# Attention entry of a two-block network: one PE permutation, one ScalarE table load and two weight conversions moved

## The edit

In each of the two layers of the first block the sums and the swap of the last query head are issued behind the third value tile instead of the first. ScalarE gets an explicit load of the table set that holds the exponential, behind the copies of the values. The two weight halves (slots 2 and 3 of the next stage) that were made between those copies and the first exponential are made behind the attention (in the first layer behind the context attention too).

```diff
@@ TensorE, block1: the value tiles @@
-                    if t == 0:
+                    if t == 2:
                         head_norm(l, KV_HEADS + HEADS - 1)
                     if t == 3:
                         last.then_inc(on(l, "v_mm"), 1)
@@ ScalarE, block1 @@
                     nc.scalar.activation(AR[:, V0 + 1024 * s:V0 + 1024 * s + n], ps(s, 0, n), ACT.Copy).then_inc(tile_free[s], 1)
-                for s in (2, 3):
-                    refill(l, "qkv", 2, s)
...
+                nc.scalar.preload_act_table_set("natural_log_exp_and_others")
                 act.drain()
                 heads("attn", 0, 4, 6)
                 if l == 0:
                     heads("attn_ctx", SEQ, 2, 2)
+                for s in (2, 3):
+                    refill(l, "qkv", 2, s)
                 act.dma_start(AR[:, POOLW:POOLW + 2048], pool_w[l]).then_inc(on(l, "pool_w"), 16)
```

## What the kernel has to compute

```python
def rms_norm(t, g):
    tf = t.astype(jnp.float32)
    ms = jnp.mean(jnp.square(tf), axis=-1, keepdims=True)
    return (tf * lax.rsqrt(ms + RMS_EPS)).astype(t.dtype) * g
...
    for l in range(DEPTH):
        ...
        zl = hl @ w_in[l] + b_in[l]
        q_l, k_l, v_l = qkv_heads(zl, q_gain[l], k_gain[l])   # rms_norm of every query and key head
        q_l = apply_rope(q_l, cos, sin)                       # rotation of pairs of channels
        k_l = apply_rope(k_l, cos, sin)
        ...
        attn_l = latent_attention(q_l, k_l, v_l, k_c, v_c)
...
    def block(qi):                                            # one of 4 blocks of 128 queries
        s = jnp.einsum('bqhgd,bkhd->bhgqk', qi, k_all, preferred_element_type=jnp.float32) * ATTN_SCALE
        p = jax.nn.softmax(s, axis=-1).astype(v_all.dtype)
        return jnp.einsum('bhgqk,bkhd->bqhgd', p, v_all)
```

## The kernel as it stood

| | us |
|---|---|
| median of 3 runs (lowest to highest) | 3275.13 (3275.01 to 3279.09) |
| profiled execution, its own time | 3278.87 |
| its span in the profile | 3277.1 |
| TensorE busy with matmuls | 3139.4 (96%) |
| VectorE busy | 1965.4 (60%) |
| ScalarE busy | 1138.8 (35%) |
| GpSimd busy | 847.7 (26%) |

### Profiler output for the unedited kernel

How to read it: one execution, slowest core, us unless ns; L and a number is a source line. 1 busy time by engine, 2 the same in 40 slices (tenths; PEclk the granted TensorE clock), 3 DMA queues, 4 the chain that set the end, 5 groups by cost and what they waited for, 6 DMA issues and landing times.

```text
span 3277.1 us, 43690 instructions
## 1 busy us (share of the span) xinstructions
PE 3139.4 (96%) x16074; PEld 2488.0 (76%) x16074; DVE 1965.4 (60%) x2691; ACT 1138.8 (35%) x1615; POOL 847.7 (26%) x332
## 2 busy tenths in 40 slices
PE   7999999999989999998999999999999998999998
PEld 4778777888878888886777677778886775777665
DVE  4887886654565253356888885584646835245433
ACT  3122254234232221123234435342224344443433
POOL 0001201233323332330021034434443321332312
PEclk9999999999999999999999999999999999999999
DMA  7441100112111122124531023222232221221211
GB/s 283 165 170 69 48 5 30 48 58 100 62 45 64 58 64 65 65 71 151 198 108 39 14 77 109 97 80 92 91 101 87 78 71 33 78 84 59 84 39 65
DMA packets 75308, 270.52 MB, mean 83 GB/s; under 512 B 8592, under 2 KB 9616, under 8 KB 74512
## 3 DMA queue, kind: packets, MB, share of 16 engines
q1 hardware_dynamic: 71376, 256.04, 23.3%
q10 hardware_dynamic: 3776, 12.32, 1.0%
HBM read 263.87 MB, written 4.46 MB: 82 GB/s over the span
## 4 chain that ended last, share of the span: by engine, by line
PE 82%; DVE 11%; DVEq 3%; ACT 2%; issue 2%; DMA 1%; SPq 0%; ACTq 0%
PE ps L551 49%; PE ps L857 11%; PE ps L517 4%; PE ps L667 2%; PE ps L790 2%; DVE arena L2082 1%; PE ps L688 1%; PE ps L655 1%; DVE x L2090 1%; PE ps L1077 1%; PE ps L770 1%; PE ps L600 1%; PE ps L1095 1%; PE ps L558 1%; PE ps L813 1%
## 5 line engine op out<-in xcount | busy, mean ns | idle before, releaser
L479 POOL TENSOR_TENSOR w_lo<-w_raw,w_hi 128x1024 fp32r<-128x1024 f32 x328 | 847.5, 2587 | 2393.0 <-ACT w_hi L1198 2392.9
L1198 ACT ACTIVATE w_hi<-w_raw 128x1024 fp32r<-128x1024 f32 x380 | 399.5, 1055 | 549.0 <-PE ps L551 299.2
L551 PE MATMUL ps<-act_hi,w_hi 128*128 128x512 f32 (+1 forms) x2608 | 552.3, 361 | 2.1 <-DVE x L1930 0.6
L551 PE MATMUL ps<-act_lo,w_hi 128*128 128x512 f32 (+1 forms) x2608 | 535.4, 354 | 0.0
L551 PE MATMUL ps<-act_hi,w_lo 128*128 128x512 f32 (+1 forms) x2608 | 534.7, 354 | 0.0
L551 PEld LDWEIGHTS ps<-act_hi,w_hi 128*128 128x128 f32 x2608 | 428.0, 188 | 119.8 <-issue 46.4
L551 PEld LDWEIGHTS ps<-act_hi,w_lo 128*128 128x128 f32 x2608 | 428.3, 188 | 71.9
L551 PEld LDWEIGHTS ps<-act_lo,w_hi 128*128 128x128 f32 x2608 | 428.1, 188 | 71.8 <-issue 0.5
L1930 DVE SCALAR_TENSOR_TENSOR x<-ps,mod,x 128x512 f32<-128x512 f32 x96 | 60.3, 658 | 290.6 <-PE ps L551 238.0
L2090 DVE SCALAR_TENSOR_TENSOR x<-arena,vec,x 128x512 f32<-128x512 f32 x336 | 230.5, 713 | 0.2 <-issue 0.2
L2082 DVE SCALAR_TENSOR_TENSOR arena<-arena,vec 128x783 f32<-128x783 f32 (+1 forms) x240 | 227.8, 949 | 0.0
(11 more groups left out here) (336 smaller groups left out, 4414.4 us busy)
## 6 DMA issues: line engine op xcount, KB each, us to landing
w_raw<-in_weights SPq DMA_DIRECT2D x380, 512.0 KB, 3.5
arena<-in_ada_w SPq DMA_DIRECT2D x75, 512.0 KB, 4.6
tmp<-in_ada_w SPq DMA_DIRECT2D x21, 512.0 KB, 5.1
x<-in_x SPq DMA_DIRECT2D x2, 1536.0 KB, 20.1
x<-in_x ACTq DMA_DIRECT2D x1, 3072.0 KB, 10.4
arena<-in_pool_w ACTq DMA_DIRECT2D x2, 1024.0 KB, 4.8
x_mid<-x ACTq DMA_DIRECT2D x1, 2048.0 KB, 7.5
x<-x_mid ACTq DMA_DIRECT2D x1, 2048.0 KB, 8.5
```

Source lines behind the costliest of these rows:

```text
L479: nc.gpsimd.tensor_tensor(WL[:, w], raw, WH[:, w].bitcast(f32), ALU.subtract).then_inc(units_split, 1)
L551: last = nc.tensor.matmul(ps(t, a, b), w[:, s * UNIT + k * P:s * UNIT + (k + 1) * P], act[:, k * TOK + a:k * TOK + b], start=(n == 0 and k ...
L1198: nc.scalar.activation(WH[:, s * UNIT:(s + 1) * UNIT], RAW[:, (s % 2) * UNIT:(s % 2 + 1) * UNIT], ACT.Copy).then_inc(hi_done, 1)
```

## Measured

Change in run time: -0.21%.

| | before | after |
|---|---|---|
| median of 20 runs each, same chips (us) | 3276.68 | 3271.27 |
| lowest to highest | 3272.55 to 3283.67 | 3268.43 to 3275.53 |
| profiled execution, its own time / span | 3278.87 / 3277.1 | 3271.29 / 3269.5 |

The ratio of the times is 0.9979, with a 95% interval of 0.9973 to 0.9985: faster by 0.21%, 4.9 to 8.8 us. Of the 3275.13 us that the prediction started from, that ratio makes 3268.3 us. The difference of the medians is 5.4 us.

The account below looks back on a forecast made before the run. TensorE was taken to bound the kernel on both sides of the attention. Gains of 6.0 us (swap) and 1.4 us per layer (entry) sum to 8.8 us of 3275.13, giving 3266.3 us, range 3263.8 to 3270.0 us.

Parts of the forecast that it names:

- The start: Both sides of the attention: TensorE bounds the kernel, without a gap through heads, values and the stage behind the attention.
- The swap: Last query head's swap, behind the third value tile: layer 0 needs 16.6 us, 6.0 us less; layer 1 gains nothing.
- The entry: First exponential, with two weight halves and table load gone from in front of it: 1.4 us gained in each layer.
- The halves behind the attention: Two weight halves moved behind the attention: ScalarE has nothing to do there, so no wait is expected.
- The sum: Whole kernel: 6.0 + 1.4 + 1.4 = 8.8 us off 3275.13, so 3266.3 us.
- The strongest way to the other side: Stages after the attention: weight stream comes late, a wait of about 6 us in each layer, giving 3278 us.

## Review

### Why the prediction was right in its sum of gains and missed a loss

The change made the kernel faster by 0.21% (4.9 to 8.8 us). The main cause is the last query head's channel swap in layer 0, now issued behind the third value tile instead of the first. Before, TensorE waited 4.08 us there for VectorE to finish the rotation of the head before it, and then ran the swap and the next eight matmuls at about half pace. With the swap alone moved the kernel took 0.9972 of the time (0.9959 to 0.9984), with it moved in layer 0 alone 0.9980 (0.9971 to 0.9989), in layer 1 alone 1.0005 (0.9996 to 1.0014).

- **The start, that TensorE bounds the kernel and runs without a gap through heads, values and the stage behind the attention: not quite.** Besides the swap's wait it already stood 0.65 us for VectorE at layer 1's last pooled window, and that is where the loss came in.

- **The swap, forecast at 6.0 us in layer 0 and nothing in layer 1: right.** The stretch from the first value tile to the scores went from 25.89 to 19.86 us in layer 0 and stayed at 19.41 us in layer 1. Reading the price off the other layer, which did the same work without the wait, caught both the wait and the slow matmuls behind it; the wait alone would have given 4.1 us. In the kernel before, the granted clock was 0.65 in the mean over the 5.7 us from the swap's start; after, from the swap's start on, it was 1.00:

```profile
383.70:389.40 5.70, 5.62 (x26) 4.61 (x27) 5.41 (x10) 0.00 (x0) 0.00 (x0) 0.65 0.01 3
```

```profile
384.50:389.40 4.90, 4.90 (x37) 4.42 (x37) 4.81 (x9) 1.09 (x2) 0.00 (x0) 1.00 0.00 0
```

- **The entry, forecast at 1.4 us in each layer: right in size, and half wrong in what earns it.** The entry is the stretch from the first scores to the second transposes, in which the first exponential has to come; it got shorter by 1.39 and 1.40 us. The prediction put the gain down to moving the two weight halves and the table load out of its way together, and took 1.4 us between 1.28 us, the load, and 2.44 us, TensorE's idle time. With the two weight halves alone moved, and the automatic load left as it was, the entry was just as short (8.52 us in layer 0, 8.90 us in layer 1): the automatic load started at 401.55, while the maximum came at 403.4. The load stood in the way before only because the halves kept ScalarE busy until 403.61. The idle time was no ceiling either: where the clock fell behind the wait, as with layer 1's halves put back, the entry was 2.66 us longer than in the changed kernel. The load takes 1.28 us in this trace and the exponential behind it starts 0.01 us later in the kernel before. The Trainium skill (ScalarE: Activation LUTs, "What ACT_TABLE_LOAD costs") gives about 1283 ns for the load and about 1380 ns for a drain beside it. The trace agrees on the load, and shows no such time between the load and the exponential.

- **The halves behind the attention, forecast to cost nothing: wrong; they cost 4.29 us in layer 1.** The step looked at ScalarE's idle time and at when TensorE needs the weights, and both held: the third unit started on time. What it left out is the third party: each half made by ScalarE starts a pass of GpSimd over 128x1024 values (the low half of the same weights), and GpSimd had been idle in that place. VectorE's eight gating steps, which read two operands in SBUF each, went from 4.91 to 11.52 us, the slowest single one from 0.69 to 2.89 us in layer 1. The price goes by the pass: in layer 1 the gating took 4.9 us with no pass beside it, 7.1 us with one (one half moved), 9.3 us with two (the halves alone moved) and 11.5 us with three (the full change), 2.2 us for each.

The kernel before shows the same in another place, layer 1's rotation of a head. Beside a ScalarE half (L1198) a step of VectorE takes its usual 0.69 us; beside a GpSimd pass (L479) a step of the same shape takes 2.28 us, where it takes 0.69 us for the next head without a pass. So in these rows it is GpSimd and not ScalarE that slows VectorE, and they could have priced the move beforehand:

```profile
1739.30 1.05 ACT L1198 ACTIVATE w_hi<-w_raw 128x1024 fp32r<-128x1024 f32 x1
1739.81 0.69 DVE L2201 TENSOR_TENSOR arena<-arena 128x512 f32<-128x512 f32 x1 [0.25 <-PE ps L734]
...
1740.54 2.39 POOL L479 TENSOR_TENSOR w_lo<-w_raw,w_hi 128x1024 fp32r<-128x1024 f32 x1 [4.84 <-ACT w_hi L1198]
...
1741.19 2.28 DVE L2214 TENSOR_TENSOR arena<-arena 128x512 f32<-128x512 f32 x1
```

The Trainium skill (SBUF — State Buffer, "Who interferes with whom") says that a VectorE instruction with two SBUF inputs contends with a GpSimd instruction that reads SBUF; the trace agrees. It calls the port pair that the two share an exclusive lock, and a step that grows from 0.69 to 2.89 us beside passes of 2.4 to 2.8 us fits.

The delay of 6.6 us on VectorE reached TensorE as a wait of 3.24 us instead of 0.65 us for the last pooled window, and the clock fell behind it: the eight matmuls that follow took 5.40 instead of 3.70 us. These two, 2.59 and 1.70 us, are the 4.29 us. With layer 1's halves back in front of the exponential the gating took 4.90 us, the wait was 0.65 us, and the stretch had 57.99 us as before; with the halves alone moved, and nothing else, the wait was there (2.75 us), the stretch took 61.81 us, and the kernel took 1.0000 of the time (0.9990 to 1.0009). So the moved halves are the cause, and not that TensorE came earlier. In layer 0 gating slowed as well, from 7.04 to 13.66 us, but nothing came of it (87.20 and 87.21 us from behind the attention to behind the pooled branch): its units are longer, 8.3 us against 5.4 us, and in the kernel before VectorE stood idle there for 0.6 to 2.7 us ahead of seven units' pooled windows, and in layer 1 for at most 0.9 us ahead of one.

- **The sum, 8.8 us: inside the range, and partly by luck.** The gains are 8.8 us in the trace too; with the loss 4.5 us are left, which alone would make 3270.6 us of the 3275.13 us, above the range of 3263.8 to 3270.0 us. The measured ratio makes 3268.3 us, 2.0 us over the forecast of 3266.3 us. The 2.4 us between the two (0.4 to 4.3 us by the interval) are in no row of the changed stages, and their cause is open; they hid more than half of the missed loss. The strongest way to the other side was looked for in the same place but in the wrong engine: it had late weights stall TensorE, where slow gating did.

### What to carry to other kernels

Before work is moved into an engine's idle time, follow what it triggers: here a ScalarE step in a free place set off GpSimd passes that slowed VectorE by 2.2 us each. A delay off the critical path costs nothing up to its slack (with one pass beside the gating, no added wait; with two 3.8 us; with three 4.3 us), so move as much as fits and not all. And where two layers do the same work, the one without the wait prices the other, clock included.

### What the runs showed of the hardware that was not expected

- The automatic table load didn't wait for what its activation waits for: with the weight halves alone moved it ran 1.9 us ahead of the maximum, as soon as ScalarE had nothing else. The load written by hand behind the value copies ran in the same place (394.93, right behind the copy).
- With the halves alone moved, layer 1's swap waited 2.68 us in the profiled execution and the swap took 2.04 us; in the kernel before and with the swap moved in layer 0 alone it didn't wait. In that execution VectorE's convolution taps had run into three GpSimd passes (2.88 to 2.89 us for a step of 0.74 us), and so were late with the tile that the swap needs. Whether the moved halves cause it or it comes by chance is open.
- Behind the same wait of 2.44 to 2.46 us for the first exponential the next four matmuls ran in 1.56 us at a granted clock of 1.00 in six cases, and in 2.33 to 2.93 us at 0.50 to 0.59 in three.
- Executions differ by some us in stages that no change touched; with the swap moved in layer 0 alone the profiled span was 3264.7 us, 12.4 us under before, of which the changed stretch explains 6. One profile's span is no measure of a change of this size. The distances inside a stage often repeat to 0.02 us, but not always: layer 0's stretch behind the attention took 87.20 or 87.21 us in six traces and 88.48 us in two, at a granted clock of 1.00 in each, and the entries moved by up to 1.3 us with the clock.
